# A second layer's modulation products: beside the output projection, or spread over the context MLP

### What is the reference?

```python
def modulation(cond, w_mod, b_mod):
    m = jax.nn.silu(cond) @ w_mod + b_mod
    return jnp.split(m[:, None, :], 6, axis=-1)
...
for layer in range(DEPTH):
    mod_c = modulation(c_ctx[None, :], w_mod[layer], b_mod[layer])
    mod_s = modulation(c, w_mod[layer], b_mod[layer])
    hc = adaln(xc, mod_c[0], mod_c[1])
    hs = adaln(xs, mod_s[0], mod_s[1])
    ...   # mixer of the layer: projections, attention, output projection
    xc = xc + mod_c[2] * out_c
    xs = xs + mod_s[2] * out_s
    xc = xc + mod_c[5] * conv_ffn(adaln(xc, mod_c[3], mod_c[4]), w_up[layer], conv_w[layer], conv_b[layer], w_down[layer])
    xs = xs + mod_s[5] * conv_ffn(adaln(xs, mod_s[3], mod_s[4]), w_up[layer], conv_w[layer], conv_b[layer], w_down[layer])
```

### What does the change do?

The second layer's modulation blocks are no longer merged with the context output projection, where they used its one bank (6) at a rate of 1.2 per unit of filler cost. They are merged with the context MLP's steps at a rate of 0.17, and take their banks from that MLP's two-bank rotation (6 and 7). The MLP's first steps no longer wait for the last modulation block.

```diff
         def filler():
             w = wout(P, 2, lds["outP"], f"w2{L}", 1, f"b2{L}", 1)
-            if L == 0:
-                w = merge(w, mod_gen(ml[1], f"w2{L}", 1), 1.2)
             yield from w
             first = (("d_wo", o.count["wo"] - 1), ("d_ad", (o.count["ad"] - 1, "tm", 7)), ("p_wo", o.count["wo"] - 1))
-            if L == 0:
-                first += (("d_mod", (23, 1)),)
             win = [(0, 512), (512, 512)]
-            yield from mlp_up(P, 2, lds["up", "P", 0], win, f"f2{L}", 2, 4, first)
-            yield from mlp_down(P, 2, lds["down", "P", 0], win, f"f2{L}", 2, "xq", first, pieces=2)
+
+            def mlp():
+                yield from mlp_up(P, 2, lds["up", "P", 0], win, f"f2{L}", 2, 4, first)
+                yield from mlp_down(P, 2, lds["down", "P", 0], win, f"f2{L}", 2, "xq", first, pieces=2)
+
+            yield from merge(mlp(), mod_gen(ml[1], "f20", 2) if L == 0 else None, 0.17)
```

### What does the profiler show before the change?

One profiled execution on the slowest core, in us unless ns is written; L12 is line 12 of the kernel. 1 busy time (PEld: TensorE's weight loads), 2 busy tenths in 40 slices (PEclk: granted clock), 3 DMA queues, 4 the chain that ended last, 5 costly groups with the idle time before them and its releaser, 6 DMA issues.

```text
span 3137.8 us, 47697 instructions; the slowest of 8 cores (3103.2 to 3137.8 us)
## 1 busy us (share of the span) xinstructions
PE 2620.4 (84%) x14688; PEld 1396.1 (44%) x14850; DVE 1713.0 (55%) x2793; ACT 1700.0 (54%) x2340; POOL 831.6 (27%) x855
## 2 busy tenths in 40 slices
PE   1777767899999789999977777668877897999999
PEld 0334333343334346666643333333333443666666
DVE  1446522455531279739726566367777335892891
ACT  1555545788766247517506766356666542670660
POOL 1224211122220124314314444122222112440340
PEclk9977889999999999999988889889999999999999
DMA  9332177221223664484583100522221458449437
GB/s 157 88 88 59 23 133 164 53 48 35 44 62 88 152 177 81 81 176 74 86 173 94 50 27 1 151 53 43 55 44 47 97 114 218 82 71 183 87 62 148
DMA packets 124097, 287.82 MB, mean 92 GB/s; under 512 B 26184, under 2 KB 53576, under 8 KB 110536
## 3 DMA queue, kind: packets, MB, share of 16 engines
q0 software_dynamic: 25792, 145.11, 27.1%
q1 hardware_dynamic: 98056, 139.65, 15.7%
HBM read 376.03 MB, written 53.62 MB: 137 GB/s over the span
## 4 chain that ended last, share of the span: by engine, by line
PE 63%; DVE 11%; DMA 8%; ACT 7%; issue 7%; SPq 2%; POOL 1%; DVEq 0%; ACTq 0%; another core or an unknown queue 0%; POOLq 0%
PE psall L904 36%; PE psall L1067 14%; PE psall L1014 5%; PE psall L1032 5%; ACT PT L1183 3%; DMA xc<-xp 3%; DVE xc L1324 2%; DVE zt L1436 2%; DMA xc<-xs 2%; PE psall L957 1%; DVE asb L1400 1%; SPq L1569 1%; DMA mring<-w_mod 1%; DVE PT L1393 1%; DVE zt L1438 1%
## 5 line engine op out<-in xcount | busy, mean ns | idle before, releaser
L904 PE MATMUL psall<-h,ring 128*128 128x343 bf16 (+2 forms) x5595 | 964.4, 329 | 89.0 <-DVE zt L1438 59.7
L1183 ACT ACTIVATE PT<-psall,gn 128x1024 bf16<-128x1024 f32 (+1 forms) x592 | 629.2, 1105 | 413.8 <-PE psall L1014 393.3
L904 PEld LDWEIGHTS psall<-h,ring 128*128 128x128 bf16 x5632 | 542.9, 98 | 486.5 <-issue 143.3
L1190 ACT ACTIVATE zt<-psall,cwT 128x341 f32<-128x341 f32 (+2 forms) x704 | 472.8, 672 | 350.0 <-PE psall L904 296.2
L1067 PE MATMUL psall<-actT,ring 128*128 128x341 bf16 (+2 forms) x2803 | 472.7, 327 | 9.3 <-DVE actT L1445 8.0
L1067 PEld LDWEIGHTS psall<-actT,ring 128*128 128x128 bf16 x2816 | 274.3, 98 | 195.6 <-issue 15.5
L1032 PE MATMUL psall<-PT,VA 128*128 128x512 bf16 (+3 forms) x1222 | 320.9, 354 | 36.4 <-DVE asb L1400 31.2
L1014 PE MATMUL psall<-QA,KT 128*128 128x512 bf16 (+3 forms) x1223 | 325.2, 357 | 25.9 <-DVE dummy L891 17.2
L1536 POOL TENSOR_TENSOR actT<-zt,zt 128x341 bf16<-128x341 f32 (+1 forms) x264 | 240.5, 911 | 394.5 <-ACT zt L1197 340.8
L1432 DVE SCALAR_TENSOR_TENSOR zt<-psall,cwT,zt 128x342 f32<-128x342 f32 (+1 forms) x528 | 303.2, 574 | 54.9
L1430 DVE SCALAR_TENSOR_TENSOR zt<-psall,cwT,zt 128x342 f32<-128x342 f32 (+1 forms) x528 | 300.3, 569 | 4.6 <-ACT zt L1190 4.6
(11 more groups left out here) (146 smaller groups left out, 2566.1 us busy)
## 6 DMA issues: line engine op xcount, KB each, us to landing
ring<-w_up POOLq DMA_DIRECT2D x66, 1024.0 KB, 8.5
ring<-w_down POOLq DMA_DIRECT2D x48, 704.0 KB, 8.8
xc<-xs SPq DMA_DIRECT2D x128, 256.0 KB, 5.9
mring<-w_mod POOLq DMA_DIRECT2D x24, 1024.0 KB, 11.3
xc<-xp SPq DMA_DIRECT2D x64, 256.0 KB, 8.7
xs<-xc SPq DMA_DIRECT2D x64, 256.0 KB, 7.4
xc<-xs SPq DMA_DIRECT2D x64, 170.5 KB, 15.6
rb<-r_mid SPq DMA_DIRECT2D x36, 256.0 KB
```

The lines of the kernel that those rows point to most:

```text
L904: last = mm(out, lhsT=l, rhs=r, start=(i == 0), stop=(i == len(pairs) - 1))
L1183: ac(out=pt[:, :, 0:w], in_=score(s)[:, :, 0:w], func=AF.Exp, bias=negB[:, st.L:st.L + 1], scale=0.125).then_inc(*sg["a_x"].mark(g))
L1190: ac(out=buf[(s["ph"], st.L)]["zt"][s["x"] % (7 if st.S else 4)][:, 0:ln], in_=one_bank(s["fring"], s["m"])[:, a0:a0 + ln], func=AF.Identi ...
```

### How fast was the old version?

| what | value |
|---|---|
| median of 3 runs | 3152.87 us (3149.71 to 3154.09) |
| profiled execution, its own time | 3139.28 us |
| its span, slowest core (all: 3103.2 to 3137.8) | 3137.8 us |
| TensorE busy, matmul | 2620.4 us, 84% |
| VectorE busy | 1713.0 us, 55% |
| ScalarE busy | 1700.0 us, 54% |
| GpSimd busy | 831.6 us, 27% |

### What did the forecast say?

TensorE runs attention slots and filler in fixed program order, so every wait of a filler product stops the attention behind it. 32 us lost (27 bank waits, 5 added) against 26 won made 6 us slower: 3159 us, range 3136 to 3180.

### Faster or slower?

Slower: a run takes 1.2% more time than it did.

| | before | after |
|---|---|---|
| median of 4 timed runs each, same chip | 3153.48 us | 3194.35 us |
| ratio of the comparable runs | | 1.0121, 95% interval 1.0077 to 1.0165 |
| comparable runs of after | | 3182.31 to 3198.92 us |
| profiled execution, its own time | 3139.28 us | 3189.77 us |
| span of the slowest core | 3137.8 us | 3188.2 us |

One of the four timed runs of each kernel (3201.08 us before; 3370.51 us after, with the clock of one die low) counts in the medians but is left out of the ratio, and so are the like runs of the experiments further on.

A forecast was written before the change was run, and what follows sets the result against it.

The forecast's parts named there:

- 26 us won back in the output projection's stretch: Output projection's stretch, emptied of modulation products: 15 to 37 us expected back, say 26.
- 32 us lost in the MLP: Context MLP with the blocks moved in: 27 us of bank waits plus 5 us added for the clock.
- about 3 us, nine times, 27 us: Up-projections: the next product waits for a bank whose eviction was only now issued; nine of twelve blocks, 27 us.
- the three attention slots that the block brings along: Up-projections: a modulation product brings three more slots ahead of the eviction, part of the wait of about 3 us.
- 5 us for the clock: Up-projections: each gap can leave the clock low; 5 us added to the loss.
- 50 us lost there: Output projection's stretch before the change: 160 us for some 108 us of work, largest single piece 20.7 us.
- the three blocks in the down-projection cost little: Context MLP's down-projection: three of the twelve modulation products fall there and cost little; no size given.
- The strongest way to the other side: Emptied first stretch wins 35 us, bank waits partly hide under the slots and cost 20; time then 3138 us.
- no more than even odds: Whole kernel: chance 0.50 for slower, 0.29 for faster by over 0.2%, 0.21 for within.

### Why the direction was right and the size was wrong

The main cause of the slower time is a wait of TensorE for a PSUM bank that comes from the order of two steps in the program. In the context MLP a modulation block was put between an up-projection product (eight 512-column products) and that product's eviction (the ScalarE step and the two VectorE steps that empty its bank), and took the other of the two banks. The next product then needs the first bank, whose eviction is issued right ahead of it. Nine blocks stand so; on every core nine gaps appear, eight of about 3.4 us and one, which a load made longer, of 6.0 to 8.2, 33 to 35 us together, where the kernel before had none of 2 us. With the eviction put ahead of the block and nothing else changed, the dense attention stage fell from 686 to 646 and 647 us, the 646 us of the kernel before, and the ratio to that kernel was 0.9992 (0.9973 to 1.0011) instead of 1.0121 (1.0077 to 1.0165).

The forecast was 6 us slower, the median 41 us slower. The direction and the mechanism were right; the step that failed is the sizes of the sum. It had 26 us won back in the output projection's stretch, where 12 came back, and 32 us lost in the MLP, where 51 were lost. Point by point:

- The prediction read the mechanism from the timeline of the kernel before: the eviction had no slack, and a block between a product and its eviction would leave TensorE idle for about 3 us, nine times, 27 us. That was right in kind and in number; the nine measured 33 to 35 us. The prediction let the three attention slots that the block brings along share in the blame. No such share is seen: with the declared cost cut to a third, one or two slots were left between the block and the next product, and the gaps were 3.0 to 3.7 us, most of them 3.4 or 3.5.
- It allowed 5 us for the clock. That term was too small. Behind the gaps the granted clock fell to 1.2 GHz, and eight products took for example 3.47 us instead of 1.89; over the up-projection's stretch the granted clock was 0.94 where it had been 0.99. On the slowest core the groups of eight right behind the nine gaps alone took 12 us longer than at the full clock. The Trainium skill's page "TensorE: Matmul & The Clock Gate", section "HAM oscillation — how this bites in real kernels", describes idle gaps between bursts (there, waits for transfers) that put the clock down each time, so that every burst starts slow. The trace of the slowest core agrees: behind each of its nine gaps eight products took 2.3 to 3.6 us, never 1.89. Gaps and clock together were some 46 of the 51 us that the up-projection's stretch lost; the rest was not taken apart. With the second layer's weight loads taken out of both kernels this loss was still 41 us, so some 10 of the 51 hang on these loads.
- It expected 26 us back from the output projection's stretch. That was the largest mis-sized term: 12 us came back. The prediction saw 50 us lost there and DMA queues 0.74 busy, and took the move of the blocks for the removal of their loads. Taking the loads alone away from the kernel before, with the blocks left in place, shortened the stretch from 160.0 to 137.6 us, 22 us, so the loads' price was sized about right. But the move takes away some 47 us of TensorE work as well, and part of that work had run while context tiles were on their way: with these loads taken out of both kernels the stretch is 95.9 us with the move and 137.6 without it, 41.7 us less for 47 us less work, so 5 us of cover were lost. And part of the loads stayed in the way: taking them out of the kernel after shortened its emptied stretch by another 5.5 us, from 101.4 to 95.9. Of the 22 us thus 12 are left. The prediction had neither of the two deductions.
- It said that the three blocks in the down-projection cost little. Right: the stretch grew by 12.4 us, about their 12 us of work. With all twelve put there the stretch took 17 us more than their work, and TensorE stood 9.9 us (on one core) for the down-projection's one-step eviction.
- The strongest way to the other side had the bank waits partly hidden under the slots. They were not hidden: ScalarE worked through its exponentials before the eviction, and TensorE did not start the slots behind the waiting product. The Trainium skill's page "PSUM — Partial Sum Buffer", section "Engine vs sequencer instructions", says that the queues of ScalarE, VectorE and GpSimdE are strictly first in, first out and that matrix products start in program order. The trace agrees: a product finished at about 559 us was evicted from 567.28 on, and TensorE stood 3.38 us with attention work in its list.

So the terms were 27 and 5 lost and 26 won, 6 us slower; the stage shows 34 and 12 lost, some 5 more not taken apart, and 12 won, 40 us slower. The forecast gave slower no more than even odds; the direction came out clear because all three errors had the same sign.

### What carries over to other kernels?

When a step is woven into a pipeline that rotates two buffers, what counts is where it stands against the release of the buffer: behind the release it cost no gap of its own here, ahead of it 3.4 us of TensorE and, nearly every time, a slow clock. Even behind the release the move did not pay: it came out level with the kernel before. Taking work out of a stretch that waits for transfers won here the 22 us that the work's own transfers cost, less 5 us of other waits that the work had covered and 5.5 us for loads that were still on their way there. A stretch's lost time is not the price of the piece that happens to stand in it; here a run without the loads was needed to tell 22 us from the 50 that the stretch was losing.

### What was not expected of the hardware?

A gap's length did not depend on the attention work ahead of it: 3.38 us with four slots, and mostly 3.4 to 3.5 (2.95 to 3.67) with one or two. And behind gaps of only 3.4 us the products ran at 1.2 GHz: on the slowest core eight took 3.2 to 3.6 us behind seven of the nine gaps, and over a stretch of 418 us the granted clock came down from 0.99 to 0.94.
